# Splitting the choice of experts from its weights, and moving ranks, lists and one shared product around the start of an expert loop

## The edit

The choice of experts (`select`) is now separate from its weights (`weigh_choices`), and the semaphore `routed` is raised behind the choice. In the `wo` loop `turn_h` comes after the first half and the router product after three of eight blocks of the second. The first three ranks stand inside the first shared product, the count and the last two ranks inside the second; ranks go to fixed columns of two PSUM banks. The first list is made ahead of the third shared product, the lists' regrouping and the second list inside it. The fourth tile's shared product goes from the prologue into the loop, so that `SHARED_PARTS` has 13 entries instead of 11, spread over the rounds 1, 3, 6, 9, 12, 14, ... 34. The weights of expert 3 are loaded without waiting for the count; the extra loop, if it runs, loads them again. Some buffers get other addresses.

```diff
 MIX_ORDER = [4, 0, 1, 2, 3]
-AHEAD = [4, 0, 1, 2]
-LATE_TILE = 3
+AHEAD = [4, 0, 1]
+LATE = [2, 3]
...
-        SHARED_PARTS = [("s2", 4, 0), ("s2", 0, 0), ("s2", 0, 1), ("s13", LATE_TILE, 0), ("s2", 1, 0), ("s13T", LATE_TILE, 0),
-                        ("s2", 1, 1), ("s2", 2, 0), ("s2", 2, 1), ("s2", 3, 0), ("s2", 3, 1)]
-        PART_EVERY = 3
+        SHARED_PARTS = [("s2", 4, 0), ("s13", 2, 0), ("s2", 0, 0), ("s13T", 2, 0), ("s2", 0, 1), ("s13", 3, 0), ("s2", 1, 0),
+                        ("s13T", 3, 0), ("s2", 1, 1), ("s2", 2, 0), ("s2", 2, 1), ("s2", 3, 0), ("s2", 3, 1)]
+        PART_ROUNDS = [1 + 11 * n // 4 for n in range(len(SHARED_PARTS))]
...
-            n, off = divmod(i - 1, PART_EVERY)
-            return n if off == 0 and 0 <= n < len(SHARED_PARTS) else None
+            return PART_ROUNDS.index(i) if i in PART_ROUNDS else None
+
+        def late_count(t):
+
+            return len(AHEAD) + LATE.index(t) + 1
...
                         body(blk * NE + e, e)
+                if after:
+                    after(extra * NE)
             return extra * NE
...
             read(sp, ("wo", 1, MIX_ORDER[-1]))
-            for s in range(1, 3):
+            for s in range(1, 4):
                 load_2(s, s)
...
             load_2(0, 0)
+            load_13(3, 3)
...
             def further_weights(n, e):
+                sp.wait_ge(w13_in[3], 16)
+                sp.wait_ge(w2_in[3], 16)
                 sp.wait_ge(ov_done, n + 1)
...
-            rounds = further(sp, further_weights)
-            sp.wait_ge(ov_done, rounds + 1)
-            load_13(3, 3)
-            load_2(3, 3)
+            def fourth_back(rounds):
+                sp.wait_ge(ov_done, rounds + 1)
+                load_13(3, 3, ov_back)
+                load_2(3, 3, ov_back)
+
+            further(sp, further_weights, after=fourth_back)
             gate_w = a["w_ple_gate"][0].rearrange("(k p) n -> p k n", p=P)
...
             for i, t in enumerate(MIX_ORDER):
-                if i == NT - 1:
-                    shared_sigmoid(AHEAD[0])
                 h_turned(t)
+                permute(i)
                 scores(t)
-                permute(i)
+            shared_sigmoid(AHEAD[0])
             shared_sigmoid(AHEAD[1])
-            shared_sigmoid(AHEAD[2])
...
             act.wait_ge(ov_done, rounds + 1)
-            for t in AHEAD[:3]:
+            shared_sigmoid(AHEAD[2])
+            for t in AHEAD:
                 shared_turned(t)
-            shared_sigmoid(AHEAD[3])
-            shared_turned(AHEAD[3])
             for k in range(UNROLL):
...
                     for k in range(KT):
-                        if c == 1 and k == KT // 2:
-                            turn_h(i - 1)
+                        if c == 1 and k == 3:
+                            router(MIX_ORDER[i - 1])
                         ins = mm(b[:, :], mT[t][:, k, :], w[c][:, k, :], start=(k == 0), stop=(k == KT - 1))
                     fills(ins, ("wo", c, t))
-                router(MIX_ORDER[i - 1])
-
-            def shared_up(t, between=None):
+                    if c == 0:
+                        turn_h(i - 1)
+
+            def shared_up(t, between):
                 w = weights(pe, "sh13")
...
                 for k in range(KT):
-                    if k == KT // 2 and between:
-                        between()
+                    if k in between:
+                        between[k]()
                     ins = mm(b[0:ROWS[t], :], hT[t][:, k, :], w[:, k, :], start=(k == 0), stop=(k == KT - 1))
...
                 t = MIX_ORDER[i]
-                key = ("rank", t)
                 pe.wait_ge(routed, i + 1)
-                b = claim(pe, key)
-                r = ROWS[t]
+                r = ROWS[t]
+                b, cs = ps[6 if i < 3 else 7], slice(NE * i, NE * i + NE)
                 for n, u in enumerate(MIX_ORDER[:i]):
-                    mm(b[0:r, 0:NE], const("ones", ROWS[u])[:, 0:r], selM[0:ROWS[u], u, :], start=(n == 0), stop=False)
-                fills(mm(b[0:r, 0:NE], const("upper", r)[:, 0:r], selM[0:r, t, :], start=(i == 0), stop=True), key)
-
-            shared_up(AHEAD[0])
-            turn_h(NT - 1)
-            for i in range(3):
-                rank(i)
+                    mm(b[0:r, cs], const("ones", ROWS[u])[:, 0:r], selM[0:ROWS[u], u, :], start=(n == 0), stop=False)
+                mm(b[0:r, cs], const("upper", r)[:, 0:r], selM[0:r, t, :], start=(i == 0), stop=True).then_inc(rank_made, 1)
+
+            def first_ranks():
+                pe.wait_ge(att_ready, 8)
+                for i in range(3):
+                    rank(i)
+
+            def last_ranks():
+                pe.wait_ge(routed, NT)
+                for t in range(NT):
+                    ins = mm(ps[7][0:1, NE * NT:NE * NT + NE], const("ones", ROWS[t])[:, 0:1], selM[0:ROWS[t], t, :], start=(t == 0), stop=(t == NT - 1))
+                ins.then_inc(rank_made, 1)
+                for i in range(3, NT):
+                    rank(i)
+
+            shared_up(AHEAD[0], {2: first_ranks, 5: lambda: turn_h(NT - 1)})
             router(MIX_ORDER[-1])
-            shared_up(AHEAD[1])
-            for i in range(3, NT):
-                rank(i)
-            b = claim(pe, ("count",))
-            for t in range(NT):
-                ins = mm(b[0:1, 0:NE], const("ones", ROWS[t])[:, 0:1], selM[0:ROWS[t], t, :], start=(t == 0), stop=(t == NT - 1))
-            fills(ins, ("count",))
-            shared_up(AHEAD[2])
+            shared_up(AHEAD[1], {4: last_ranks})
...
             def further_products(n, e):
-                read(pe, ("s13", AHEAD[2]))
+                read(pe, ("wo", 1, MIX_ORDER[-1]))
                 read(pe, ("r", MIX_ORDER[-1]))
...
                     for kk in range(2):
-                        ins = mm(ps[2 + c][:, :], eactT2[:, kk, :], ov_w2[:, kk, 512 * c:512 * c + 512], start=(kk == 0), stop=(kk == 1))
+                        ins = mm(ps[2 + 2 * c][:, :], eactT2[:, kk, :], ov_w2[:, kk, 512 * c:512 * c + 512], start=(kk == 0), stop=(kk == 1))
                 ins.then_inc(ov_p, 1)
...
-            rounds = further(pe, further_products)
+            def fourth_back(rounds):
+                pe.wait_ge(ov_back, 32)
+
+            rounds = further(pe, further_products, after=fourth_back)
             pe.wait_ge(ov_v, rounds * V_STEPS + 1)
...
             make_list(0, 0)
-            for t in AHEAD[:3]:
-                shared_turn(t)
-
-            def second_list():
-                regroup_list(0, 0, 7)
-                make_list(0, 1)
-
-            shared_up(AHEAD[3], second_list)
-            regroup_list(1, 1, 7)
+            shared_up(AHEAD[2], {2: lambda: regroup_list(0, 0, 7), 4: lambda: make_list(0, 1), 6: lambda: regroup_list(1, 1, 7)})
             make_list(0, 2)
-            shared_turn(AHEAD[3])
+            shared_turn(AHEAD[0])
             regroup_list(2, 2, 7)
             make_list(0, 3)
-            read(pe, ("s13T", AHEAD[3]))
-            read(pe, ("s13", AHEAD[3]))
+            for t in AHEAD[1:]:
+                shared_turn(t)
+            read(pe, ("s13T", AHEAD[2]))
+            read(pe, ("s13", AHEAD[2]))
             for k in range(UNROLL):
...
-            def route(t):
+            def select(t):
                 r = ROWS[t]
...
                 link(v.match_replace(repl[0:r, :], e8[0:r, :], msk[0:r, :], -2e30))
-                link(v.tensor_scalar(selM[0:r, t, :], repl[0:r, :], -1.5e30, None, ALU.is_le))
+                v.tensor_scalar(selM[0:r, t, :], repl[0:r, :], -1.5e30, None, ALU.is_le).then_inc(routed, 1)
+
+            def weigh_choices(t):
+
+                r, sr = ROWS[t], sS[0:ROWS[t], t, :]
+                dve.wait_ge(routed, MIX_ORDER.index(t) + 1)
                 link(v.tensor_tensor(ggate[0:r, :], sr, selM[0:r, t, :], ALU.mult))
...
                 link(v.tensor_tensor(incl[0:r, :], incl[0:r, :], selM[0:r, t, :], ALU.subtract))
-                v.tensor_scalar(V8[0:r, t, :, 4], incl[0:r, :], float(NTOK), P * t - BIG, ALU.mult, ALU.add).then_inc(routed, 1)
+                link(v.tensor_scalar(V8[0:r, t, :, 4], incl[0:r, :], float(NTOK), P * t - BIG, ALU.mult, ALU.add))
...
             def place(t):
-                r = ROWS[t]
-                key = ("rank", t)
-                b = take(dve, key)
-                frees(v.scalar_tensor_tensor(out=posm[0:r, t, :], in0=b[0:r, 0:NE], scalar=1.0, in1=selM[0:r, t, :],
-                                             op0=ALU.add, op1=ALU.mult), key)
-                mine(key)
+                r, i = ROWS[t], MIX_ORDER.index(t)
+                dve.wait_ge(rank_made, 3 if i < 3 else NT + 1)
+                link(v.scalar_tensor_tensor(out=posm[0:r, t, :], in0=ps[6 if i < 3 else 7][0:r, NE * i:NE * i + NE], scalar=1.0, in1=selM[0:r, t, :],
+                                            op0=ALU.add, op1=ALU.mult))
                 link(v.tensor_scalar(posm[0:r, t, :], posm[0:r, t, :], -1.0, None, ALU.add))
...
```

(66 more changed lines are left out.)

## The computation

```python
def swiglu(x, w13, w2):
    a, b = jnp.split(x @ w13, 2, axis=-1)
    return (jax.nn.silu(a) * b) @ w2

def moe(h, w_router, router_bias, w_exp13, w_exp2, w_sh13, w_sh2):
    N = h.shape[0]
    s = jax.nn.sigmoid((h @ w_router).astype(jnp.float32))
    sb = s + router_bias.astype(jnp.float32)
    grp = sb.reshape(N, N_GROUPS, N_EXPERTS // N_GROUPS)
    grp_score = jnp.sum(lax.top_k(grp, 2)[0], axis=-1)
    _, gidx = lax.top_k(grp_score, TOPK_GROUPS)
    gmask = jnp.sum(jax.nn.one_hot(gidx, N_GROUPS, dtype=jnp.float32), axis=1) > 0
    emask = jnp.repeat(gmask, N_EXPERTS // N_GROUPS, axis=1)
    _, eidx = lax.top_k(jnp.where(emask, sb, -jnp.inf), TOP_K_EXPERTS)
    gate = jnp.take_along_axis(s, eidx, axis=1)
    gate = gate / jnp.sum(gate, axis=-1, keepdims=True) * ROUTED_SCALE
    combine = jnp.einsum('nk,nke->ne', gate, jax.nn.one_hot(eidx, N_EXPERTS, dtype=jnp.float32)).astype(h.dtype)
    y = swiglu(h, w_sh13, w_sh2)
    for e in range(N_EXPERTS):
        y = y + combine[:, e:e + 1] * swiglu(h, w_exp13[e], w_exp2[e])
    return y
# in the step: h = layer_norm(ALPHA * x + mix @ w_out); h = layer_norm(ALPHA * h + moe(h, ...))
```

## The kernel as it stood

| | |
|---|---|
| median of 3 runs | 1324.16 us (1323.36 to 1326.03) |
| profiled execution | 1322.94 us, span 1321.3 us |
| TensorE (PE) busy | 1232.8 us, 93% |
| VectorE (DVE) busy | 671.0 us, 51% |
| GpSimd (POOL) busy | 430.1 us, 33% |
| ScalarE (ACT) busy | 309.7 us, 23% |
| HBM traffic | 298.65 MB read, 30.60 MB written, 249 GB/s over the span |
| mean granted TensorE clock | 0.958 |
| time of the chain that ended last | PE 58%, DMA 18%, issue 8%, POOL 7%, DVE 6%, ACT 2% |

### Its profile

How to read it: one execution, slowest core, us unless ns; L and a number is a source line. 1 busy time by engine, 2 the same in 40 slices (tenths; PEclk the granted TensorE clock), 3 DMA queues, 4 the chain that set the end, 5 groups by cost and what they waited for, 6 DMA issues and landing times.

```text
span 1321.3 us, 21776 instructions
## 1 busy us (share of the span) xinstructions
PE 1232.8 (93%) x7601; PEld 524.9 (40%) x7601; DVE 671.0 (51%) x1502; ACT 309.7 (23%) x590; POOL 430.1 (33%) x546
## 2 busy tenths in 40 slices
PE   7999989999997799997999999999999898998897
PEld 3555544455454544553333332333333222322343
DVE  1337848966885446664344344344334433324784
ACT  1136584443452301220111011111111101011211
POOL 4464527012332000004444434444344433431021
PEclk9979999999996999988999999999999998998899
DMA  8262220032111490134899999999999999999741
GB/s 263 63 193 54 52 88 1 0 127 72 48 45 33 179 362 22 60 132 139 319 409 413 404 391 404 410 410 414 415 407 411 415 413 408 412 407 367 285 138 40
DMA packets 92816, 317.94 MB, mean 241 GB/s; under 512 B 42409, under 2 KB 44237, under 8 KB 76328
## 3 DMA queue, kind: packets, MB, share of 16 engines
q1 hardware_dynamic: 68816, 268.61, 52.7%
q0 software_dynamic: 23904, 48.03, 10.2%
HBM read 298.65 MB, written 30.60 MB: 249 GB/s over the span
## 4 chain that ended last, share of the span: by engine, by line
PE 58%; DMA 18%; issue 8%; POOL 7%; DVE 6%; ACT 2%; SPq 0%; POOLq 0%; DVEq 0%; PEldq 0%; ACTq 0%
PE ps L1449 12%; DMA y_rows<-arena 10%; PE ps L1811 9%; POOL arena L1048 7%; DMA arena<-in_w_exp 5%; PE ps L1987 4%; PE ps L1740 4%; PE ps L1826 4%; PE ps L1435 4%; PE ps L1421 3%; PE ps L1543 3%; PE ps L1594 2%; PE ps L1698 2%; DMA arena<-y_rows 2%; PE ps L1617 2%
## 5 line engine op out<-in xcount | busy, mean ns | idle before, releaser
L1811 PE MATMUL ps<-arena 128*32 128x512 f32 x3072 | 349.8, 608 | 20.3 <-issue 10.1
L1048 POOL DMA_INDIRECT arena<-h_rows,arena x192 | 195.8, 1020 | 326.9 <-DVE arena L2353 273.8
L1119 ACT ACTIVATE arena<-ps 128x512 f32<-128x512 f32 (+11 forms) x274 | 123.8, 483 | 349.5 <-PE ps L1421 174.6
L1811 PEld LDWEIGHTS ps<-arena 128*32 128x32 f32 x3072 | 101.7, 112 | 239.5 <-issue 239.5
L1826 PE MATMUL ps<-arena 128*32 128x512 f32 x1536 | 176.9, 601 | 5.9 <-DMA arena<-in_w_exp 5.3
L1449 PE MATMUL ps<-arena 128*128 128x512 f32 (+1 forms) x368 | 161.6, 594 | 0.0
L2340 DVE TENSOR_SCALAR arena<-ps,arena 128x9 f32<-128x9 f32 x48 | 10.8, 226 | 235.2 <-issue 229.1
L1344 ACT ACTIVATE arena<-ps 128x256 f32<-128x256 f32 x48 | 18.5, 384 | 373.8 <-PE ps L1811 373.8
L1449 PEld LDWEIGHTS ps<-arena 128*128 128x128 f32 x368 | 68.9, 191 | 84.4 <-issue 83.5
L1826 PEld LDWEIGHTS ps<-arena 128*32 128x32 f32 x1536 | 52.6, 111 | 120.5 <-issue 113.9
L1421 PE MATMUL ps<-arena 128*128 128x128 f32 (+2 forms) x469 | 66.7, 283 | 18.5 <-ACT arena L1252 5.6
(11 more groups left out here) (232 smaller groups left out, 1405.7 us busy)
## 6 DMA issues: line engine op xcount, KB each, us to landing
arena<-in_w_exp SPq DMA_DIRECT2D x64, 2048.0 KB, 14.8
arena<-in_w_exp SPq DMA_DIRECT2D x64, 1024.0 KB, 15.6
arena<-y_rows SPq DMA_DIRECT2D x21, 512.0 KB, 10.0
arena<-in_w_in SPq DMA_DIRECT2D x5, 2048.0 KB, 8.9
arena<-in_x_prompt SPq DMA_DIRECT2D x8, 512.0 KB, 6.8
arena<-in_w_out SPq DMA_DIRECT2D x2, 2048.0 KB, 12.6
arena<-h_rows,arena POOLq DMA_INDIRECT x192
arena<-in_w_ple_gate SPq DMA_DIRECT2D x1, 3072.0 KB, 30.4
```

What stands on the lines that cost most here:

```text
L1048: pool.indirect_dma_start(out=xg[k % 2][:, 256 * j:256 * j + 256], out_offset=None, in_=h_quarters, in_offset=bass.IndirectOffsetOnAxis(ap ...
L1119: return nc.scalar.activation(out, in_, ACT.Copy, scale=scale)
L1811: ins = mm(ps[k % 2][w, :], xgT[k % 2][:, kk, w], w13[c % 4][:, kk, :], start=(kk == 0), stop=(kk == KT - 1))
```

## On the chip

Faster: a run takes 0.69% less time than it did.

The changed kernel takes 1314.26 us (median of 5, 1310.78 to 1319.99), the kernel before 1323.36 us (median of 5) in the same series. The ratio is 0.9931, 95% interval 0.9913 to 0.9948. The profiled execution took 1310.78 us, with a span of 1309.1 us against 1321.3 us.

A forecast was written before the change was run, and what follows sets the result against it. The prediction took a chain through TensorE, VectorE and GpSimd to bound the front, and TensorE and the DMA together the loop. 12 us gained in front minus 4 us lost in the loop gave 8 us, 1316 us, range 1309 to 1321.

The forecast's parts named there:

- a front 12 us shorter: Ahead of the expert loop: first row numbers 12 us or so earlier, so the loop starts at about 604 instead of 616.50.
- a loop 4 us longer: In the expert loop: the added shared product holds back the next weight loads in the fourth round, 4 us lost.
- The other side: Front and loop: first list not earlier, 7 us less in front, 9 us more behind, about 1327 us; slower given 0.05.
- The last router product starts about where it did: Ahead of the loop: TensorE reaches the last router product about where it did, without the 1.39 us wait for VectorE.
- Count and ranks in the middle of a product: Ahead of the loop: counts and ranks stand inside the next shared product, the first list straight behind it, near 589.
- Row numbers 12 us earlier: Ahead of the first gather: first row numbers at 593 to 595 instead of 606.48, 12 us or so earlier.
- the same 10 us from there to the loop: From the first row numbers to the loop's first product: 10 us as before, so the loop starts at about 604.
- The product that goes into the loop: Fourth round of the loop: one shared product of 7.13 us and its transposes are added, with 4 us taken as lost.
- The fourth expert's weights save nothing by themselves: Ahead of the loop: the fourth expert's 3 MB are in before the loop starts either way, so no time saved by themselves.

## Review

### Why the prediction was right, and what it missed

It forecast 1316 us (1309 to 1321), from a front 12 us shorter and a loop 4 us longer; the front is the part from the first output product to the first product of the expert loop. The kernel takes 1314.26 us against 1323.36 us, with a front 13.0 us shorter and a loop 3.1 us longer by the profiles. The other side, about 1327 us (its own terms add up to 1326), needed a front only 7 us shorter and a loop that takes the whole added product and more; neither came.

**The main cause is that the first expert list now comes 11.0 us earlier on TensorE.** By the two traces, 7.0 us of that are the third shared product, which stood ahead of the list and now stands behind it; 3.2 us are TensorE's clock, as the last router product and the second shared product now run at full clock; 1.1 us are the earlier start of the last router product; and 0.3 us are lost to a wait. Row numbers, gather, transposition and the loop's first product form a chain behind that list. With the third shared product put ahead of the first list again, and the first two lists and their regroupings straight behind it, the loop started 5.2 us later (106.93 against 101.71 us after the first output product). That kernel took 1321.49 us, nearly the time before the change, but its loop was 3.5 us longer as well, and most of that is not explained.

Point by point:

- **The last router product starts about where it did, without the wait of 1.39 us for VectorE.** Right: 1.1 us earlier, no wait. Its move was not undone alone.
- **Count and ranks in the middle of a product, the first list straight behind it, near 589.** Right: 589.85 in the time of the trace before (88.05 us after the first output product, against 99.06). The early signal and the early count work together. In the changed kernel the choice is signalled at 580.48, and its weights are ready only 3.1 us later. With the signal raised only behind the weights, TensorE waited 3.50 us in the middle of the product, the loop started 7.2 us later and the kernel took 1320.55 us. With the count also put behind its product, the product ran while VectorE made the weights and the loop started only 3.8 us later; the kernel took 1317.38 us.
- **Row numbers 12 us earlier and the same 10 us from there to the loop.** Both terms were somewhat off, in opposite directions. The row numbers come 13.8 us earlier: 11.0 us for the list, and 2.8 us because they follow the list after 2.82 us instead of 5.62, where the prediction allowed 4 to 6. By the traces, VectorE turns to the list 1.1 us behind its start instead of 3.4, and TensorE's regrouping no longer stands behind half a product. From the row numbers to the loop it was 10.84 us instead of 10.02. So the front is 11.0 + 2.8 - 0.8 = 13.0 us shorter.
- **The product that goes into the loop.** The prediction charged 4 us of its 7.1 for it, because the fourth round is too early for a backlog of loads. The loop is 3.1 us longer. With the added product cut to one block the loop was 3.65 us shorter, and the DMA share stayed at 1.00 where it had fallen to 0.81. The 3.1 us agree with the bytes: 550 us into its loop the changed kernel had moved 1.2 MB less than the one before, 3.0 us at 411 GB/s. The early round is shown only in part: with the product six rounds later the loop was 1.5 us shorter, not 3. The prediction also left out that the second late product moved, from round 10 to 14.
- **What the move of that product brings.** The prediction counted no gain for it, and none is there: with a shared product put back ahead of the loop, behind the third list, the sum of front and loop stayed as it was (701.74 against 701.72 us) and the kernel took 1312.96 us. The move pays nothing; the order of the rest pays.
- **The fourth expert's weights save nothing by themselves.** Not settled: when they were requested behind the count, the gather ahead of the loop took 0.66 us longer and the kernel 1316.31 us, with an interval that overlaps the changed kernel's.
- **What the prediction left out is TensorE's clock.** Before the change, behind the wait of 1.39 us and a row of small rank products, the granted clock was 0.66 over 10 us (578 to 588), that is about 6.8 us at 1.2 GHz, and the second shared product took 9.71 us where the third took 7.13. In the changed kernel the window 574 to 584 has 1.00. The gain is 2.5 us in that product and 0.7 us in the router product (2.75 against 2.00 us each). The place near 589 holds only with the shared product at full clock, and the prediction gives no reason why it should run faster than before; to this extent it was lucky. The Trainium skill, "TensorE: Matmul & The Clock Gate", section "What's actually happening", says that an idle array is gated to 1.2 GHz and a busy one runs at 2.4. The two levels are those of these rows, but TensorE was not idle here: it had one wait of 1.39 us among small products.

### What to carry to other kernels

Find the small result that a long serial chain waits for (here a list of row numbers). Order the in-order engine so that the producers of this result go first, and let large independent products fill the waits between them. Moving such a product out of the front altogether paid nothing here: what it gave the front, 4.8 us, the full loop lost. A wait put into the middle of a product costs more than its length if TensorE drops its clock behind it: cover the producer's latency with the product's second half, or let the product run through. A product added to a loop that fills both TensorE and the DMA costs what it keeps the DMA from moving; in a later round this seems to be less.

### What the runs showed of the hardware that was not expected

- **A short wait costs a multiple of itself through the clock.** With a wait of 3.50 us in the middle of a shared product, the granted clock went to 0.50 and the second half took 6.07 us instead of 3.65; 3.1 us of added wait moved the loop by 7.2 us. Before the change a wait of 1.39 us among small products was followed by a clock of 0.66 over 10 us and a product of 9.71 instead of 7.13 us.
- **More work can keep the clock.** With the shared product in the gap ahead of the loop TensorE's wait there fell from 2.24 to 0.47 us and the loop's first product took 7.07 us instead of 8.73; over its first 12 us the granted clock was 1.00 instead of 0.86.
- **Loops with the same order differ by up to 4 us from kernel to kernel.** The five kernels with the added product in the fourth round have loops of 599.7, 600.0, 601.7, 602.0 and 603.6 us, the four without it 595.2 to 598.5 us. The groups do not mix, and their means are 4.7 us apart (601.4 against 596.7), so the loss is real; but one pair of profiles sizes it only to within 2 us or so. The length goes with the bytes moved in the loop's first 550 us: 217.2 MB at 600.0 us and 216.2 MB at 603.6 us in the first group, 218.3 to 218.6 MB in the second. Part of a longer loop is there at its start, where the first products ran at a lower clock (9.51 instead of 8.73 us in the longest). Why the rest differs was not found.
